# Two reorderings in a two-branch decoder layer: readout copies and values sooner, two state products one projection later

**Trace summary.** One profiled execution on the slowest core, in us unless ns is written; L12 is line 12 of the kernel. 1 busy time (PEld: TensorE's weight loads), 2 busy tenths in 40 slices (PEclk: granted clock), 3 DMA queues, 4 the chain that ended last, 5 costly groups with the idle time before them and its releaser, 6 DMA issues.

```text
span 820.0 us, 18280 instructions; the slowest of 8 cores (815.6 to 820.0 us)
## 1 busy us (share of the span) xinstructions
PE 792.9 (97%) x5665; PEld 477.4 (58%) x5740; DVE 464.1 (57%) x919; ACT 428.5 (52%) x734; POOL 411.4 (50%) x428
## 2 busy tenths in 40 slices
PE   6999999999999999999999999989999999999995
PEld 2665656666656656656657656545555555555442
DVE  2447758758768758768667678632122122122777
ACT  2637747748657748557657567343211211211886
POOL 4237658556668565667564676561221221221465
PEclk9999999999999999999999999999999999999998
DMA  8987856473656463445731336853509311111494
GB/s 129 165 161 141 150 115 114 108 120 89 137 97 120 120 115 83 127 88 109 167 72 65 94 89 118 174 130 102 95 9 152 54 28 25 52 52 52 157 302 190
DMA packets 52348, 91.59 MB, mean 112 GB/s; under 512 B 29296, under 2 KB 34432, under 8 KB 51104
## 3 DMA queue, kind: packets, MB, share of 16 engines
q1 hardware_dynamic: 43952, 60.98, 27.8%
q0 software_dynamic: 8304, 29.44, 23.5%
HBM read 85.18 MB, written 26.28 MB: 136 GB/s over the span
## 4 chain that ended last, share of the span: by engine, by line
PE 84%; DMA 5%; issue 3%; DVE 3%; ACT 3%; POOL 1%; DVEq 0%; SPq 0%; ACTq 0%; POOLq 0%
PE PS L758 28%; PE PS L932 26%; PE PS L772 11%; PE PS L997 7%; DMA kd<-keT 2%; DMA xst<-xb 2%; PE PS L824 2%; PE PS L827 1%; PE PS L785 1%; DVE P L1389 1%; DMA S<-s 1%; PE PS L860 1%; PE PS L805 1%; PE PS L862 1%; PE PS L800 1%
## 5 line engine op out<-in xcount | busy, mean ns | idle before, releaser
L758 PE MATMUL PS<-xT,wu 128*128 128x512 bf16 x767 | 180.4, 379 | 2.8 <-ACT vbf L1133 1.1
L491 POOL TENSOR_TENSOR mT<-m,thb 128x413 bf16<-128x413 f32 (+1 forms) x40 | 42.2, 1056 | 163.0 <-DVE thb L1501 163.0
L758 PEld LDWEIGHTS PS<-xT,wu 128*128 128x128 bf16 x800 | 75.1, 98 | 77.2 <-issue 1.3
L932 PE MATMUL PS<-xT,wu 128*128 128x413 bf16 (+1 forms) x640 | 118.9, 338 | 0.6 <-DVE so L1465 0.6
L932 PE MATMUL PS<-onT,wu 128*128 128x413 bf16 (+1 forms) x640 | 118.8, 338 | 0.0
L1495 DVE SCALAR_TENSOR_TENSOR m<-tha,PS 128x413 f32<-128x413 bf16 (+1 forms) x40 | 23.4, 585 | 133.8 <-PE PS L932 128.8
L562 POOL CAST S0b<-S 128x1024 bf16<-128x1024 f32 x32 | 33.4, 1044 | 123.8 <-DVE S L1457 66.1
L1219 ACT ACTIVATE tha<-PS 128x413 bf16<-128x413 f32 (+1 forms) x40 | 20.7, 516 | 135.9 <-PE PS L932 135.9
L932 PEld LDWEIGHTS PS<-xT,wu 128*128 128x128 bf16 x640 | 62.2, 98 | 49.8 <-issue 0.8
L932 PEld LDWEIGHTS PS<-onT,wu 128*128 128x128 bf16 x640 | 62.2, 98 | 48.8
L552 POOL TENSOR_TENSOR onT<-G,rst 128x512 bf16<-128x512 f32 x64 | 80.6, 1288 | 0.0
(11 more groups left out here) (174 smaller groups left out, 1339.9 us busy)
## 6 DMA issues: line engine op xcount, KB each, us to landing
S<-s SPq DMA_DIRECT2D x32, 512.0 KB, 6.8
s<-S SPq DMA_DIRECT2D x32, 512.0 KB, 3.6
wu<-wp POOLq DMA_DIRECT2D x21, 512.0 KB, 9.5
wu<-fw POOLq DMA_DIRECT2D x8, 1024.0 KB, 10.2
xtp<-xtok SPq DMA_DIRECT2D x16, 512.0 KB, 6.1
y<-xn SPq DMA_DIRECT2D x16, 512.0 KB, 4.0
onT<-wp POOLq DMA_DIRECT2D x7, 512.0 KB, 12.0
xst<-xb POOLq DMA_DIRECT2D x4, 512.0 KB, 18.7
```

Source lines behind the costliest of these rows:

```text
L491: e.tensor_tensor(mT[:, dc, t0:t0 + n], m1[k % 2][:, 0:n], thb[k % 2][:, 0:n], op=ALU.add).then_inc(mt_pool.s, mt_pool.up(k))
L758: mm = e.matmul(bank[:], lhsT=wslot(st.p, piece)[:, col:col + 128], rhs=x[:, c, t0:t0 + BLK], start=(c == 0), stop=(c == 7))
L932: mm = e.matmul(bank[:, 0:n], lhsT=wu[:, 2 * (dc % 3) + q // 2, w0:w0 + 128], rhs=rhs, start=(c == 0), stop=(c == 7))
```

**Timings so far.**

| | before |
|---|---|
| median of 3 runs | 822.13 us (821.34 to 822.14) |
| the profiled execution | 821.84 us, span of its slowest core 820.0 us |
| spans of the 8 cores | 815.6 to 820.0 us |
| TensorE (PE) busy | 792.9 us, 97% |
| VectorE (DVE), ScalarE (ACT), GpSimd (POOL) busy | 57%, 52%, 50% |
| granted clock of TensorE | 0.994 to 0.997 |
| PE busy in 320 to 360 us, in 400 to 440 us | 38.97 us, 39.69 us |
| PE busy in 520 to 560 us (start of the merge stage) | 36.05 us |
| PE busy in 620 to 780 us (rest of the merge stage and more) | 159.84 us |

**Task.**

```python
h = jnp.einsum('btd,de->bte', x, w_in)                      # one projection, 8 x 128 deep
gq, gk, gv, gr, ga, hq, hf, hi, hr, mg_a, mg_b = jnp.split(h, SPLIT_POINTS, axis=-1)
# branch A (GLA): decay from ga; branch B (HGRN2): decay and keys from hf, queries hq, values hi
def step(S, inp):                                           # a chunk of tokens, carried state S
    b = jnp.cumsum(gb, axis=2)
    o_inter = einsum(qb * exp(b), S)
    scores = einsum(qb, kb, exp(where(mask, b_t - b_s, -inf)))
    o_intra = einsum(scores, vb)
    S_new = exp(b_last) * S + einsum(kb * exp(b_last - b), vb)
    return S_new, o_inter + o_intra
o_a = head_rmsnorm(o_a) * silu(gr); p_a = einsum(o_a, w_br_gla)
o_b = head_rmsnorm(o_b) * silu(hr); p_b = einsum(o_b, w_br_hgrn)
y = einsum(sigmoid(mg_a) * p_a + sigmoid(mg_b) * p_b, w_out)
out = LayerNorm(alpha * x + y)                              # also new states, prompt and sample
```

**Patch.** In a step (from step 2 on) the state products of heads 0 and 1 are issued later: that of head 0 behind the second forget-gate projection, that of head 1 behind the projection "Hr". In blocks with b = 2 ScalarE copies the second half of the GLA values before two exponentials over the norms and two of the third head's decay, not after them. In the merge stage VectorE copies the readouts of sample group 14 before it updates group 15, and GpSimd converts the first state tile of group 15 one item earlier.

```diff
--- before.py
+++ after.py
@@ -484,8 +484,8 @@
             elif k == 3:
                 for o in range(4):
                     pool_on(e, steps[15], o)
+                pool_copy(e, 15, 1)
             elif k == 4:
-                pool_copy(e, 15, 1)
                 pool_copy(e, 15, 0)
             e.wait_ge(mrg_dve.s, mrg_dve.at(k, 1))
             e.tensor_tensor(mT[:, dc, t0:t0 + n], m1[k % 2][:, 0:n], thb[k % 2][:, 0:n], op=ALU.add).then_inc(
@@ -615,16 +615,14 @@
             pe_scores(e, p, 2)
         else:
             pe_fm(e, st, "f", 0)
-            if p is not None:
-                pe_scores(e, p, 0)
-                pe_update(e, p, 0)
+            pe_scores(e, p, 0)
             pe_fm(e, st, "f", 1)
-            if p is not None:
-                pe_scores(e, p, 1)
-                pe_update(e, p, 1)
-                pe_fm(e, p, "Hr", 0)
-                pe_scores(e, p, 2)
-                pe_update(e, p, 2)
+            pe_update(e, p, 0)
+            pe_scores(e, p, 1)
+            pe_fm(e, p, "Hr", 0)
+            pe_update(e, p, 1)
+            pe_scores(e, p, 2)
+            pe_update(e, p, 2)
             pe_fm(e, st, "q", 0)
             if st.p == 0:
                 pe_ga(e, st.b)
@@ -1069,6 +1067,8 @@
             e.activation(out=g[h][:], in_=g[h][:], func=AF.Exp, scale=-1.0, bias=lc1[:, hd:hd + 1]).then_inc(
                 gate_act.s, gate_act.up(i, h, "I"))
         act_v(e, st, 0)
+        if st.b == 2:
+            act_v(e, st, 1)
         if p is not None:
             act_rstd_exp(e, p, 0)
             act_rstd_exp(e, p, 1)
@@ -1080,7 +1080,8 @@
             gate_act.s, gate_act.up(i, 2, "E"))
         e.activation(out=g[2][:], in_=g[2][:], func=AF.Exp, scale=1.0 / 16.0).then_inc(
             gate_act.s, gate_act.up(i, 2, "I"))
-        act_v(e, st, 1)
+        if st.b != 2:
+            act_v(e, st, 1)
         if st.b == 1:
             act_sample_second(e, st.p, 0)
             act_sample_second(e, st.p, 1)
@@ -1507,10 +1508,10 @@
                 dve_og(e, p, 3)
             elif k == 1:
                 dve_update(e, 14, 0)
+                dve_so(e, 14, 1)
             elif k == 2:
-                dve_so(e, 14, 1)
+                dve_so(e, 14, 0)
                 dve_update(e, 15, 1)
-                dve_so(e, 14, 0)
             elif k == 3:
                 dve_update(e, 15, 0)
             elif k == 4:
```

**Outcome.** The edit hardly moved the run time (-0.48%).

| | before | after |
|---|---|---|
| median | 822.13 us | 818.81 us |
| ratio to before, 95% interval | | 0.9952, 0.9937 to 0.9966 |
| span of the slowest core in the profile | 820.0 us | 815.5 us |
| spans of the 8 cores | 815.6 to 820.0 us | 812.6 to 815.5 us |
| granted clock | 0.994 to 0.997 | 0.994 to 0.998 |

The change makes the kernel 3.3 us faster by the medians (0.4%), and 0.5% by the ratio. One of the five runs after the change took 971.95 us, with the cores of one die at a granted clock of 0.81 to 0.82; it counts in the median of the table and not in the ratio. The engines do the same work: the first part of the page after gives their busy time, which for VectorE, ScalarE and GpSimd is within 0.7 us of before (464.1, 428.5, 411.4 us).

The account below looks back on a forecast made before the run. TensorE, busy 97% of the span at 2.4 GHz, was taken as the bound. Terms -1.6 - 0.4 + 0.7 - 1.2 - 0.4 gave -2.9 us, taken as -2.4 us: 819.7 us, range 817.8 to 822.3 us.

Parts of the forecast that it names:

- other cores' waits differ: Whole kernel: the reason given for taking -2.4 us instead of the terms' sum of -2.9 us.
- The values' copy: Between 60 and 515 us: copying the values' second half earlier removes TensorE's three waits, 1.6 us in all.
- near tie: Steps: second mask about 2.9 us after first state product, projection reusing its bank about 3.0 us; 14 stalls, about +0.7 us.
- The strongest way to the other side: Steps: every step stalls 0.3 us or more, 4.2 us against 3.6 us won, about 823.5 us; slower given 0.07.
- The transposed keys: Steps: state products behind one more projection give transposes 1.9 us more, removing one 0.4 us wait for a key tile.
- The readout copies: Merge stage: copy goes before the update waiting for a state load; of TensorE's 2.79 us wait, about 1.2 us won.
- the cap: Merge stage: next merge product needs a bank the update frees near 545.5 us, not 546.7 us, so only about 1.2 us.
- The conversion: Merge stage: converting earlier saves the readout's wait of 0.39 us, counted as -0.4 us.

**Why the prediction was right, and which of its terms were off.**

The kernel went from 822.13 to 818.81 us, 3.3 us faster; forecast were 2.4 us, and 2.9 us by the sum of its terms. The main cause is two sets of waits of TensorE that the new orders take away: three waits for ScalarE to copy the second half of the GLA values out of their bank, and the waits for readout copies and a conversion at the start of the merge stage. With the values' copy alone moved the kernel took 820.15 us (ratio to before 0.9972), with the three merge moves alone 820.29 us (0.9975), with the state products alone 821.39 us (0.9990, which the noise does not tell from 1). In the traces of the whole change the three step boundaries behind a moved value copy give 2.04 us (medians over the cores), the merge stage 1.41 us, and two stretches that the state products shorten 0.27 and 0.15 us. The forecast came out low for two reasons: it charged 0.7 us for a stall that never came, and it took 2.4 us in place of the sum's 2.9 us, "other cores' waits differ", without a number for it.

- **The values' copy: right in its mechanism, a fifth too small.** Forecast was 1.6 us, the listed wait of TensorE for ScalarE's copy. Measured were 0.58, 0.82 and 0.64 us, 2.04 us in all, and 2.0 us with this part alone. The step that missed is taking the idle time in the brackets as the cost. On core 2 one such boundary took 1.05 us from the start of the readouts (the small products ahead of the wait) to the start of the next projection, and takes 0.20 us now: 0.85 us less, where the bracket showed 0.71 us. The bracket starts only where the readouts are shown to end, 0.34 us after their start, though the next product can start after 0.20 us.
- **A wait that was not forecast, its cause open.** On cores 6 and 7 the third head's state product now waits 0.30 and 0.39 us for its transposed keys in step 11, and that stretch grew by 0.46 and 0.57 us, 0.13 us on average. The line of core 7, where before there was no such wait:

```profile
359.46 0.60 PE L798 MATMUL PS<-vbf,kd 128*128 128x256 bf16 x4 [0.39 <-DMA kd<-keT]
```

  The values' copy, which now stands ahead of the third head's exponentials, is the near suspect, but with it alone no core had such a wait, and with the whole change and a load of weights moved besides, the same stretch stayed within 0.01 us of before on all cores.
- **The state products: the near tie was there, the stall was not.** Forecast was a near tie between the second mask and the projection that reuses its bank, priced at 0.05 us of stall a step, 0.7 us in all; this term was wrong. On core 3 the mask ends 0.17 us before the projection starts, close to the 0.1 us that the forecast worked out, and TensorE waited for it on no core in steps 2 to 15. That it fell on the good side was luck as much as foresight. The strongest way to the other side, 0.3 us of stall a step, was near: with the first state product one short product (0.22 us) later still, the steps from 2 on grew by 5.0 us in all and the kernel took 824.04 us.
- **The transposed keys: right where the move acts, too large, and offset.** Forecast was that 1.9 us more room removes a wait of 0.4 us. In steps 2 to 15 the waits of heads 0 and 1 for their keys did go: 5 in 32 core traces of the four kernels with the products in their old place, none in 24 of the three with them in the new one. The stretch that held most of them, from step 12 to 13, now takes 29.95 or 29.96 us on all cores; before it took up to 30.55, and the gain is 0.15 us on average, 0.59 on the core from which the 0.4 us was read. But waits of the third head, whose product was not moved, were listed once in those 32 traces and 7 times in those 24, so that the listed waits for transposes in these steps come to 0.10 us a core without the move and 0.17 us with it: no gain in total. Won and not forecast were 0.27 us in step 2, where one projection now reuses a bank freed earlier.
- **The readout copies: right, and the cap too.** Forecast were 1.2 us and not the listed 2.79 us, because the next branch product needs a bank that the update behind the late state load frees. It is so: on core 2 the wait of 2.79 us at the outer product became one of 1.61 us at the branch product behind it. The load's time differs from one execution to the next, and for one and the same load time the items 2 to 4 are 1.1 us shorter (on seven of eight cores they took 3.3 us plus the load's time before, and 2.2 us plus it after). Where the load is early only the first copy counts: a wait of 0.55 us for it, which the forecast does not mention, is gone, and that gives 0.70 us on every core. Averaged over the cores the two stretches gave 0.99 us. What the forecast passed over is that the wait of 2.79 us was of one core: two of the eight had none, and two had 0.5 and 0.7 us.
- **The conversion: right.** Forecast 0.4 us, measured 0.42 us on every core; with the readout copies moved alone it stayed at 0.
- **What set the cap.** The state load of 1 MB (two tiles) ran beside a 1 MB load of weights of which the first product needs some 50 us later. With those weights issued later on all cores, the update behind the state load started 6.0 us after the load's issue, not 8.8 (core 3; 5.8 and 7.7 us on average), the branch product's wait is absent on seven cores, and the kernel took 816.52 us, ratio 0.9924 (0.9910 to 0.9938), against 0.9952 (0.9937 to 0.9966) of the change. The stretch itself gave 0.89 us on average over the cores and 1.96 us on core 3, and the mean span of the cores fell by 1.0 us. The Trainium skill, "DMA: Bandwidth & Descriptors", section "Issuing engines are not separate DMA queues", says that transfers started by different engines run interleaved on the same 16 DMA engines; by that rule, the runs agree. They do not tell a core's own weights from those of its neighbours, which were moved too. How much of the rest of the difference between the two ratios is noise stays open, as the two kernels were not timed side by side.

**What to carry to other kernels.**

Where TensorE is busy 97% of the time at the full clock, as here, what was won were short waits at a ring bank: find which engine's order stands in front of the read that frees it, and move that read ahead of work that nobody waits for. Size it by start-to-start distances of TensorE on all cores, not by the bracket of one: brackets were up to 0.15 us short, and a wait of 2.79 us on one core was none on another. When a wait ends at a load, moving the work before it turns the wait into another one; compare such stretches at the same load time, and look at what shares the DMA engines with that load.

**What was not expected of the hardware.**

- Between two profiles, stretches in which TensorE waits for no load or transpose repeat to a few hundredths of a microsecond on every core, while those that end at the state load differ by up to 3 us. Nearly all of that is the load's own time (5.6 to 9.4 us before the change); so the start (-1.0 to +1.4 us) and this stretch are noise in a comparison of two profiles.
- The rest of it is the clock of TensorE. With the readout copies moved alone, two cores stood idle for 2.25 and 1.97 us in front of the branch product, their granted clock fell to 0.50 (1.2 GHz), and the 16 products that followed took 4.51 and 4.64 us where they take 2.96 us otherwise. Other waits of 1.9 to 2.8 us in the same items passed at the full clock.
- A delay of 0.22 us in TensorE's order cost 0.36 us a step on average: the wait appears at the second half of the third head's state product, since with the product moved further it is this one, earlier in the order, that reuses the mask's bank.
- A 1 MB load next to the state load went with 7.7 us from the latter's issue to the update behind it, on average over the cores, and 5.8 us without it, while the page's mean DMA load over the span is only 112 GB/s.
